# Projection weights split in quarter blocks, and half of an output projection moved into the ticks of differential attention

**Trace summary.** One profiled execution on the slowest core, in us unless ns is written; L12 is line 12 of the kernel. 1 busy time (PEld: TensorE's weight loads), 2 busy tenths in 40 slices (PEclk: granted clock), 3 DMA queues, 4 the chain that ended last, 5 costly groups with the idle time before them and its releaser, 6 DMA issues.

```text
span 2650.1 us, 43855 instructions
## 1 busy us (share of the span) xinstructions
PE 2550.9 (96%) x18387; PEld 2440.7 (92%) x18387; DVE 802.4 (30%) x1224; ACT 755.4 (29%) x900; POOL 836.1 (32%) x247
## 2 busy tenths in 40 slices
PE   7999999889899999999999999999997999999997
PEld 7999999888689999999999999998774799999997
DVE  3220222685552211224322022212225522112233
ACT  4221223123432212224322122312323432212233
POOL 3333333532123333333333333331110233333332
PEclk9999999999999999999999999999998999999998
DMA  4222213321112222222222221232225022222222
GB/s 153 79 81 95 88 62 109 63 80 65 50 70 92 71 74 93 73 79 80 96 79 76 94 76 66 103 127 77 74 73 165 38 80 86 71 97 80 75 72 73
DMA packets 67828, 220.84 MB, mean 83 GB/s; under 512 B 13894, under 2 KB 33222, under 8 KB 52106
## 3 DMA queue, kind: packets, MB, share of 16 engines
q1 hardware_dynamic: 51104, 200.61, 21.8%
q10 hardware_dynamic: 16618, 18.69, 2.4%
HBM read 207.95 MB, written 11.33 MB: 83 GB/s over the span
## 4 chain that ended last, share of the span: by engine, by line
issue 53%; PE 32%; POOL 11%; DVE 2%; ACT 1%; POOLq 0%; DMA 0%; DVEq 0%; SPq 0%; ACTq 0%
POOL wl L597 11%; PE ps L661 9%; PE ps L663 9%; PE ps L662 9%; PE ps L1066 1%; PE ps L1023 0%; ACT wr L1259 0%; DMA raw<-in_up 0%; PE ps L845 0%; PE ps L777 0%; PE ps L1081 0%; PE ps L858 0%; POOL prod L613 0%; DVE rowB L1985 0%; POOLq L652 0%
## 5 line engine op out<-in xcount | busy, mean ns | idle before, releaser
L597 POOL TENSOR_TENSOR wl<-raw,wr 128x2048 fp32r<-128x2048 f32 (+3 forms) x206 | 808.7, 3927 | 1728.9 <-ACT wr L1259 1728.9
L661 PE MATMUL ps<-xr,wr 128*128 128x288 f32 x4096 | 1225.2, 299 | 44.9 <-POOL wl L597 32.8
L662 PE MATMUL ps<-xl,wr 128*128 128x288 f32 x4096 | 1222.9, 299 | 0.0
L663 PE MATMUL ps<-xr,wl 128*128 128x288 f32 x4096 | 1216.8, 297 | 0.0
L661 PEld LDWEIGHTS ps<-xr,wr 128*128 128x128 f32 x4096 | 777.0, 190 | 53.6 <-issue 30.4
L662 PEld LDWEIGHTS ps<-xl,wr 128*128 128x128 f32 x4096 | 775.1, 189 | 1.1
L663 PEld LDWEIGHTS ps<-xr,wl 128*128 128x128 f32 x4096 | 775.8, 189 | 0.0
L1259 ACT ACTIVATE wr<-raw 128x2048 fp32r<-128x2048 f32 (+1 forms) x200 | 351.5, 1757 | 302.6 <-PE ps L663 267.1
L662 PE MATMUL ps<-hl,wr 128*128 128x288 f32 x1408 | 420.1, 298 | 0.0
L663 PE MATMUL ps<-hr,wl 128*128 128x288 f32 x1408 | 418.8, 297 | 0.0
L661 PE MATMUL ps<-hr,wr 128*128 128x288 f32 x1408 | 416.3, 296 | 0.0
(11 more groups left out here) (356 smaller groups left out, 1409.4 us busy)
## 6 DMA issues: line engine op xcount, KB each, us to landing
raw<-in_up SPq DMA_DIRECT2D x88, 1024.0 KB, 4.8
raw<-in_down SPq DMA_DIRECT2D x32, 768.0 KB, 4.4
raw<-in_mixin SPq DMA_DIRECT2D x24, 1024.0 KB, 4.8
raw<-in_down SPq DMA_DIRECT2D x32, 640.0 KB, 3.8
raw<-in_ple SPq DMA_DIRECT2D x16, 640.0 KB, 3.8
raw<-in_mixout SPq DMA_DIRECT2D x8, 1024.0 KB, 4.9
kring<-in_kc SPq DMA_DIRECT2D x16, 256.0 KB, 4.2
vring<-in_vc SPq DMA_DIRECT2D x16, 256.0 KB, 2.8
```

The costliest lines, as they stand in the source:

```text
L597: ins = e.tensor_tensor(wl[s][:, c], raw[s][:, c], wr[s][:, c].bitcast(F32), ALU.subtract)
L661: e.matmul(out, wrt, xrt, start=first, stop=False)
L662: e.matmul(out, wrt, xlt, start=False, stop=False)
L663: return e.matmul(out, wlt, xrt, start=False, stop=last)
```

**Old kernel.**

- time, median of 3: 2647.48 us
- the profiled execution, own time: 2651.95 us
- its span: 2650.1 us
- mean granted TensorE clock: 0.984
- TensorE busy: 2550.9 us (96%)
- GpSimd busy: 836.1 us (32%)
- VectorE busy: 802.4 us (30%)
- ScalarE busy: 755.4 us (29%)

**Computes.**

```python
def trunk(x, p, even_states, odd_past, W):
    h = x
    for l in range(DEPTH):                       # DEPTH = 2
        h = h + 0.5 * swiglu(rms_norm(h, W['ffn_norm1'][l]), W['ffn1_wi'][l], W['ffn1_wo'][l])
        hn = rms_norm(h, W['mix_norm'][l])
        mix, st = even_mixer(...) if l % 2 == 0 else odd_mixer(...)
        h = h + mix
        h = h + 0.5 * swiglu(rms_norm(h, W['ffn_norm2'][l]), W['ffn2_wi'][l], W['ffn2_wo'][l])
        gate = jax.nn.sigmoid(rms_norm(h, W['ple_norm'][l]) @ W['ple_wg'][l])
        h = h + gate * (p[l] @ W['ple_wp'][l])
    return rms_norm(h, W['final_norm']), ...

def even_mixer(hn, state, W, j):                 # layer 0
    a_val, a_gate, q, k, v, o, gates = jnp.split(hn @ W['ev_w_in'][j], SPLIT_EVEN, axis=-1)
    u = a_val * jax.nn.sigmoid(a_gate)
    full = jnp.concatenate([conv_buf, u], axis=1)
    c = depthwise convolution of full with 31 taps, plus bias; then layer norm and silu -> a_out
    h, C1, n1, m1 = mlstm_scan(...)              # 4 heads of 128
    mix = jnp.concatenate([a_out, sigmoid(o) * h], axis=-1) @ W['ev_w_out'][j]

def odd_mixer(hn, past, W, j, layer):            # layer 1
    # differential attention, 4 heads of 2 x 64, and stick-breaking attention, 8 heads of 64
    oc = diff_attention(...)                     # softmax(a) - lam * softmax(b), times v
    os_ = stick_breaking(...)
    oc = oc * lax.rsqrt(jnp.mean(oc * oc, axis=-1, keepdims=True) + 1e-6) * hg * (1.0 - lam_init)
    mix = jnp.concatenate([oc, os_], axis=-1) @ W['od_w_out'][j]
```

**Patch.** Seven things are done together:

- The zone of on-chip memory that holds the mixers' tensors and the feed-forward's `hr` and `hl` starts at a multiple of 64 bytes from `xr`, in place of 32.
- Each low part of a weight block is made by four instructions on a quarter of the columns each; before, only the first two blocks were. The semaphore still rises once, after the last.
- The tap products of the sample tokens come one to two blocks later in GpSimd's order, and VectorE sums them correspondingly later.
- The output projection of layer 1 becomes two of 4 input tiles each. `out_sb` (stick-breaking's half) is cut in 16 half tiles (12 matmuls, 288 tokens), one in each of ticks 4 to 19, all in bank 5, each added to `h` by VectorE; `out_diff` follows attention.
- For that, turned rows use bank 4 alone instead of banks 4 and 5, and the buffers `rows` and `rowsT` leave weight slot 1 for parts of `ok1` and `ov1`.
- The four sample jobs move from places 2, 6, 11 and 16 of the list of 20 to places 6, 10, 15 and 18, and one more tick is run on VectorE.
- Head 0's bias strip is loaded and masked by itself, the others' in tick 2; the stick-breaking outputs are split in ticks 0 to 2, two at a time.

The host packs `out_sb` and `out_diff` as the even layer's output weights are packed. Context lines are left out where they add nothing.

```diff
@@ -114,7 +114,8 @@
         else:
-            add(("out", l), "mixout", 4, 4, (KD, KD))
+            add("out_sb", "mixout", 4, 2, (TM,) * 4)
+            add("out_diff", "mixout", 6, 2, (TM,) * 4)
         ffn(2 * l + 1)
@@ -164,7 +165,7 @@
     tiny = sb("tiny", [P, 64])
-    ZONE = top[0]
+    ZONE = (top[0] - XR_AT + 63) // 64 * 64 + XR_AT
     vtmp = [hd, sq, tg, sg]
@@ -233,7 +234,9 @@
     ok = [sb(f"ok{i}", [P, TM, T], at=z) for i in range(2)]
+    ROWS_AT = z[0] - TM * T * 4
     ov = [sb(f"ov{i}", [P, ST, DA], at=z) for i in range(2)]
+    ROWST_AT = z[0] - ST * DA * 4
     qs = sb("qs", [P, HEADS, NB, 2, TB], at=z)
@@ -344,8 +347,15 @@
     SAMPLES = TM
-    MAPS = [(0, hh, 0, i) for hh in range(HEADS) for i in ((0, SAMPLES, 1, 2, 3) if hh else (0, 1, SAMPLES, 2, 3))]
+    MAPS = [(0, hh, 0, i) for hh in range(HEADS) for i in range(TM)]
+    for pair, u in enumerate((6, 10, 15, 18)):
+        MAPS.insert(u, (0, pair, 0, SAMPLES))
     N = len(MAPS)
+    def beside(u):
+        return max([m[1] for m in MAPS[:u] if m[3] != SAMPLES])
     SAMPLE_AT = [u for u, m in enumerate(MAPS) if m[3] == SAMPLES]
@@ -360,20 +370,28 @@
+    OUT_TICK = 4
+    OUT_BANK = 5
+    def out_piece(tick):
+        n = tick - OUT_TICK
+        return divmod(n, 2) if 0 <= n < 2 * KD else None
     def score_bank(u, c):
         kind, hh, c, i = MAPS[u]
-        return 6 + (hh + (i == SAMPLES)) % 2
+        return 6 + ((beside(u) + 1) if i == SAMPLES else hh) % 2
             e.wait_ge(S("values_done"), u - 3)
-        dst, b = rowsT[u % 4], 4 + u % 2
+        dst, b = rowsT[u % 4], 4
         w = width(u)
@@ -494,8 +512,9 @@
             e.wait_ge(S("tile_done"), done_at("v0", 3))
-            e.dma_start(strip[:], scratch[:, P - 1:P - 1 + P * (GL - 1)].rearrange("h (p x) -> p h x", x=GL - 1)[:, :, 0:SEQ]
-                        ).then_inc(S("strip_loaded"), 16)
+            by_row = scratch[:, P - 1:P - 1 + P * (GL - 1)].rearrange("h (p x) -> p h x", x=GL - 1)
+            e.dma_start(strip[:, 0, :], by_row[:, 0, 0:SEQ]).then_inc(S("first_strip"), 16)
+            e.dma_start(strip[:, 1:, :], by_row[:, 1:, 0:SEQ]).then_inc(S("strip_loaded"), 16)
             for hh in range(HEADS):
@@ -562,6 +581,8 @@
             for pair in range(PAIRS):
+                if pair == 2:
+                    load_pair(ph["out_diff"], 0)
                 if pair < 2:
@@ -569,14 +590,12 @@
                 load_cache(pair)
-            with e.Fori(1, p.nb // 2) as i:
-                load_pair(p, i)
             p = ph[name]
-            if name in ("qk0", "v0"):
+            if name in ("qk0", "v0", "out_diff"):
                 continue
-            if name == ("out", 1):
+            if name == "out_sb":
                 load_odd(p, ph["qk0"], ph["v0"])
@@ -588,7 +607,7 @@
-        def low_part(p, i, s, pieces=1):
+        def low_part(p, i, s, pieces=4):
@@ -597,7 +616,7 @@
-        def low_parts(p, i, pieces=1):
+        def low_parts(p, i, pieces=4):
             for s in range(2):
@@ -626,16 +645,16 @@
-        low_parts(ph[order[0]], 0, 4)
+        low_parts(ph[order[0]], 0)
         for name in order:
                     low_part(p, n // 2, n % 2)
-                    if name == "glu" and n:
-                        sample_taps(n - 1)
-                    if (name, n) == ("kv", 0):
-                        sample_taps(TM - 1)
+                    if name == "glu" and n >= 2:
+                        sample_taps(n - 2)
+                    if name == "kv" and n < 2:
+                        sample_taps(n + 2)
                 continue
@@ -1002,15 +1021,15 @@
             e.wait_ge(S("probs_done"), u + 1)
-            if u >= 2:
-                e.wait_ge(S("probsT_copied"), u - 1)
+            if u:
+                e.wait_ge(S("probsT_copied"), u)
             nblk = (w + P - 1) // P
                 if other is None:
-                    mm = e.transpose(ps[0:wb, 4 + u % 2, b * P:(b + 1) * P], src[:, b * P:b * P + wb], C("ident"))
+                    mm = e.transpose(ps[0:wb, 4, b * P:(b + 1) * P], src[:, b * P:b * P + wb], C("ident"))
                 else:
-                    mm = e.matmul(ps[0:wb, 4 + u % 2, b * 64:(b + 1) * 64], src[:, b * P:b * P + wb], other,
+                    mm = e.matmul(ps[0:wb, 4, b * 64:(b + 1) * 64], src[:, b * P:b * P + wb], other,
                                   start=True, stop=True)
@@ -1152,6 +1171,25 @@
+        def out_half(t, hf):
+            p = ph["out_sb"]
+            s, within = t // 4, t % 4
+            if (t, hf) == (0, 0):
+                e.wait_ge(S("mix_ready"), HEADS + HEADS)
+            if hf == 0:
+                if within == 0:
+                    e.wait_ge(S(f"w_split{s}"), p.n0 // 2 + 2)
+                e.wait_ge(S("tile_evacuated"), p.t0 + t + CR_EVAC)
+            else:
+                e.wait_ge(S("half_added"), t + 1)
+            x0, x1 = hf * HALF, (hf + 1) * HALF
+            for k in range(TM):
+                a, b = (within * TM + k) * P, (within * TM + k + 1) * P
+                mm = mm3(ps[:, OUT_BANK, 0:HALF], wr[s][:, a:b], wl[s][:, a:b],
+                         xr[:, k, x0:x1], xl[:, k, x0:x1], k == 0, k == TM - 1)
+            mm.then_inc(S("tile_done" if hf else "half_done"), 1)
         for tick in range(N + 5):
@@ -1184,6 +1222,8 @@
                                  ok[0][r, hh, 0:w], start=True, stop=True).then_inc(S("scores"), 1)
+            if out_piece(tick):
+                out_half(*out_piece(tick))
             if 3 <= tick < N + 3:
@@ -1194,9 +1234,9 @@
                     e.wait_ge(S(f"values_loaded{hh % 2}"), 16 * 2 * NPG * (hh // 2 + 1))
-                    if hh:
-                        e.wait_ge(S("attn_copied"), hh)
+                    e.wait_ge(S("attn_copied"), beside(u))
+                    if SAMPLE_AT.index(u) and beside(SAMPLE_AT[SAMPLE_AT.index(u) - 1]) == beside(u):
+                        e.wait_ge(S("sample_copied"), SAMPLE_AT.index(u))
                     for g in range(NPG + 1):
@@ -1205,9 +1245,9 @@
                 else:
-                    if i == 0 and hh:
-                        e.wait_ge(S("sample_copied"), hh)
+                    if i == 0 and hh >= 2:
+                        e.wait_ge(S("attn_copied"), hh - 1)
+                        e.wait_ge(S("sample_copied"), sum(v < u for v in SAMPLE_AT))
                     f = slice(hh * P, (hh + 1) * P)
@@ -1231,7 +1271,8 @@
-        gemm(("out", 1), xin(5), lambda tile, k: ("mix_ready", HEADS + k + 1) if tile == 0 else None)
+        gemm("out_diff", lambda tile, k: (xr[:, TM + k, :], xl[:, TM + k, :]),
+             lambda tile, k: ("mix_ready", HEADS + TM + k + 1) if tile == 0 else None)
         ffn(3, 6)
@@ -1667,6 +1708,7 @@
+        out_blocks = blocks("out_sb")
         for k in range(SB_TICKS):
@@ -1697,8 +1739,11 @@
                                  ).then_inc(S("attn_copied"), 1)
-            if 3 <= tick < 3 + HEADS:
-                mixed_high(tick - 3)
+            if tick < HEADS // 2:
+                mixed_high(2 * tick)
+                mixed_high(2 * tick + 1)
+            if tick in (2, OUT_TICK + KD):
+                next(out_blocks)
         for hh in range(HEADS):
@@ -1710,7 +1755,7 @@
-        out_phase(("out", 1), 6)
+        out_phase("out_diff", 6)
         e.wait_ge(S("kv_stored"), 32)
@@ -1831,8 +1876,14 @@
             step(e.memset(qbd[:], 0.0))
+            e.wait_ge(S("first_strip"), 16)
+            step(e.tensor_tensor(strip[:, 0, SEQ - P:SEQ], strip[:, 0, SEQ - P:SEQ], C("neg_incl"), ALU.add))
+            settle()
+        def later_tables():
             e.wait_ge(S("strip_loaded"), 16 * (1 + 4 * HEADS))
-            for hh in range(HEADS):
+            for hh in range(1, HEADS):
                 step(e.tensor_tensor(strip[:, hh, SEQ - P:SEQ], strip[:, hh, SEQ - P:SEQ], C("neg_incl"), ALU.add))
@@ -1959,9 +2010,9 @@
             e.wait_ge(S("u_ready"), 2 * j + 2)
+            if j >= 2:
+                sum_taps(j - 2)
             conv_taps(CONV_TAPS.get(("glu", j), 0))
-            if j:
-                sum_taps(j - 1)
@@ -2007,8 +2058,8 @@
                 normed(vtmp[t - 4][:], t % 2, done_at("kv", t))
-            if t == 1:
-                sum_taps(TM - 1)
+            if t in (1, 2):
+                sum_taps(TM - 3 + t)
             conv_taps(CONV_TAPS.get(("kv", t), 0))
@@ -2327,6 +2378,16 @@
+        def add_half(t, hf):
+            part = h[:, t, hf * HALF:(hf + 1) * HALF]
+            if hf:
+                e.wait_ge(S("tile_done"), done_at("out_sb", t))
+            else:
+                e.wait_ge(S("half_done"), t + 1)
+            e.tensor_tensor(part, ps[:, OUT_BANK, 0:HALF], part, ALU.add
+                            ).then_inc(S("tile_evacuated" if hf else "half_added"), 1)
         hg = tiny[:, 32:32 + HEADS]
@@ -2336,8 +2397,9 @@
         odd_tables()
+        e.wait_ge(S("kv_stored"), 32)
         sample_queries(0)
-        for tick in range(N + 5):
+        for tick in range(N + 6):
```

(21 more changed lines are left out.)

**Effect.** Faster: a run takes 1.2% less time than it did.

| | before | after |
|---|---|---|
| time, median | 2647.66 us (2645.49 to 2650.29, 4 runs) | 2614.2 us (2611.85 to 2618.51, 4 runs) |
| ratio | | 0.9875, 95% interval 0.9858 to 0.9892 |
| the profiled execution, own time | 2651.95 us | 2614.36 us |
| its span | 2650.1 us | 2612.2 us |
| mean granted clock | 0.984 | 0.987 |

The forecast was 2632 us with a range of 2620 to 2645.

A forecast was written before the change was run, and what follows sets the result against it. TensorE was taken to bound the kernel, busy 2550.9 of 2650.1 us. Attention's 10 and convolution's 5 us, with 0 for quarters and grid, gave 2647.5 - 10 - 5 = 2632.5; predicted 2632 us, 2620 to 2645 in 8 of 10 cases.

The forecast's parts named there:

- the new grid brings 0: Matmuls reading the moved zone: their products take 296 ns against 299 for xr, so the new address gains 0.
- VectorE is the next limit, 5 us: Convolution: tap products behind low parts remove most of TensorE's wait, but VectorE limits next, so 5 us gained.
- Attention: 140 becomes 129 us, a gain of 10: Differential attention through its output projection: later sample jobs and sixteen half tiles in ticks cut about 140 to about 129 us.
- at full clock that work is about 64 us: Differential attention, 84 us after the key wait: TensorE's 72.05 busy us at clock 0.88 would be about 64 at full clock.
- the idle time, forecast to shrink to 15 us or so: Differential attention and projection: start gap about 4 us, some 7 of holes, about 4 while heads are scaled.
- The exposed heads after the last tick: End of differential attention: about 4 us, because no stick-breaking products are left while heads are scaled.
- Quarters: 0: Low parts on GpSimd: splitting a subtraction adds instructions on an engine busy 32% of the time, so 0 gained.
- The strongest way to the other side: Half-tile adds and the single bank lengthen 20 ticks by 1 us each, VectorE eats convolution's gain: 2657 us; slower 0.05.

**Why the prediction was wrong.**

The direction was right, the size was not. The measured gain was 33.5 us against 15 forecast, and the step that failed worst was the dismissal of the new zone address.

**Main cause, and the step that failed: "the new grid brings 0".** The zone is the region that holds the activations of all down-projections, and of the up-projections of the second, third and fourth feed-forward; it moved by 32 bytes. The prediction compared mean durations of two groups of matmuls, 296 ns with activations from the zone and 299 ns from the other buffer, and concluded that the place of an operand does not matter. The reading failed twice. The second group was not one of the other buffer: the profile leaves buffer numbers out, and 2112 of its 4096 matmuls read the zone. And matmuls overlap, each lasting about 300 ns with the next starting 133 ns after it, so the rate is the distance from start to start. That was 134.4 ns for activations in the zone and 133.3 ns for those outside; after the move it is 132.2 ns in the zone. Moving only the zone, in the kernel before, took 2633.41 us against 2653.98: 21 us, ratio 0.9921 (0.9909 to 0.9934). The sum closes: 9378 matmuls of three feed-forwards at 2.2 ns make 21 us, and 1056 in the first one's down-projections at 1.1 ns another 1. This alone is more than the whole forecast. Moving it by 96 bytes instead, to a multiple of 128, gave 133.3 ns and 9 us. Within the whole change the second, third and fourth feed-forward became 6.9, 5.5 and 7.0 us shorter; with only the zone put back the changed kernel took 2629.05 us, 9 us more by ratios and 15 by spans. Its feed-forwards took 17.6 us longer, less than those 22, in part because the matmuls of the second then ran at 133.3 and not at 134.4 ns. Why the address matters stays open. The evidence for two rates was to be had before: in the fourth feed-forward TensorE was busy 100% at full clock, and counting matmuls there against a stretch that read the other buffer shows them.

**"VectorE is the next limit, 5 us" in the convolution stage.** That most of the wait for a low part would go was right; the limit behind it was not there, and the term was mis-sized. The stage became 13.9 us shorter, and with the old order of the taps put back it took 92.2 us in place of 77.5, the kernel 2636.39 us, by ratios 15 us more. The 8.4 us wait for a low part went whole. VectorE did not take the gain over: the wait for `kT` that follows shrank as well, from 6.6 to 3.7 us. TensorE's idle time in the stage fell from 15.2 to 3.7 us, which is 11.5. Its busy time fell from 75.4 to 73.0 us for the same 536 matmuls, as the granted clock, a mix of the levels of 1.2 and 2.4 GHz, rose from a mean of 0.92 to 0.98 once the pauses were gone. Together that is 13.9.

**"Attention: 140 becomes 129 us, a gain of 10".** The stage gained 7.7 us, but not for the reason given. With the attention part alone in the kernel before (half projection in the ticks, later sample jobs, one bank for turned rows, split strips) nothing was gained: 2653.62 against 2652.46 us, ratio 1.000 (0.9985 to 1.0015). One term that failed was "at full clock that work is about 64 us" in place of 72: of these 8 us came 0.8, as TensorE's busy time in the stage went from 132.7 only to 131.9 us, with the clock at 0.94 after 0.91, and with the attention part alone it rose to 134.4, at 0.91. The other was the idle time, forecast to shrink to 15 us or so: with this part alone it was 20.7 us against 21.0 before, and only with the quarters 14.0. The 9.8 us wait for keys became a 7.5 us wait for the first half tile's `xl`, with 3.1 us more for `h`, since the filler work needed operands from VectorE, which had the strips, the sample queries and the softmax of the first ticks to do first and was busy for 12.8 of 13 us there, 5.05 of them with one subtraction that is 0.75 us long elsewhere (next paragraph). The sum itself was loose as well: 140 less 129 is 11, and the 64 us come from a stretch that reached 3.8 us into the projection counted beside it. The exposed heads after the last tick cost 2.9 us, near the 4 forecast.

**"Quarters: 0".** The sum cannot be told from right, but the reason was wrong. With each low part made by one instruction again the kernel took 2614.11 us, ratio 0.9858 (0.9835 to 0.9881), the same as with quarters within the intervals. But they gave and took. In the first gated embedding, whose blocks last TensorE 8 us each (60 matmuls of 133 ns), four instructions of 0.88 us instead of one of 2.9 us made TensorE wait 6.7 us in place of 4.2, and the stage grew by 3.8 us; the first and third feed-forward grew by 1.3 us each. In attention they saved 8.5 us (154.4 to 145.9). The cause that the trace shows is VectorE, which stood still behind undivided low parts: a subtraction with both inputs in SBUF that met a GpSimd subtraction of 4.66 us took 5.05 us against 0.75, and 1.8 us at most with quarters. TensorE's waits for `xl` fell with it from 10.8 to 7.2 us and those for `h` from 3.9 to 2.6; how the rest of the 8.5 us divides was not worked out. The Trainium skill, "SBUF — State Buffer", section "Who interferes with whom", says that a VectorE instruction with two SBUF inputs contends with a GpSimd instruction that reads SBUF, and that the pair of ports they share is an exclusive lock. The trace agrees: 5.05 us, ending 0.6 us after GpSimd's instruction.

**The strongest way to the other side**, longer ticks from added VectorE work and a single bank for turned rows, came half true: without the quarters the attention part brought nothing, though it did not make the kernel slower. The single bank was not the cause: TensorE's waits for turned rows fell from 3.3 to 0.2 us. What took the place of the old waits was that for the half tiles' operands.

**What to carry to other kernels.**

For a kernel bound by a saturated TensorE, measure the distance from matmul to matmul for each buffer by itself, not the mean duration of a group, and try the places of the moving operand within 128 bytes: it is one constant, and here 32 bytes gave 0.8%. Put work that waits for a slow partner behind work that TensorE waits for in an engine's order, and cut a long GpSimd instruction where VectorE has to pass it with two SBUF inputs, but not where the low part itself is on TensorE's path. Filler for TensorE's holes only pays if its operands are ready when the hole opens.

**What the runs showed of the hardware.**

- The distance between back-to-back 128x128 by 288-column matmuls in `fp32r`, at full granted clock, has three levels that depend on where the activations start: 132.2 ns at 64 bytes past a multiple of 128, 133.3 ns at a multiple of 128, and 133.3 or 134.4 ns at 32 bytes past it. All rows of these buffers are multiples of 128 bytes apart, and the weight buffers start at multiples of 128. `xr`, which starts at a multiple of 128, ran at 133.3 ns in all kernels. Whether the place counts by itself or relative to that of the weights was not tried, nor was a start 96 bytes past a multiple of 128.
- The level at 32 bytes was not fixed by the address: 133.3 ns in the first feed-forward's down-projections and 134.4 ns in all later feed-forwards of the kernel before, and 133.3 ns in the second feed-forward of the changed kernel with only the zone put back. These held through whole feed-forwards; but in the latter kernel the last 480 down-projection matmuls of the first and of the third feed-forward went back and forth between the two levels, at steps of some 120 matmuls. What sets it is open.
- Under stick-breaking attention (1375 matmuls) the same program text took from 212.3 us (the change with only the zone put back) to 224.9 us (the change with only the old order of the taps), though none of the edits is in that stage. The granted clock goes with it, a mean of 1.00 in the first and 0.94 in the second; what lowers it there is open:

```profile
1759.00:1971.30 212.30, 204.98 (x1377) 164.97 (x1375) 48.99 (x66) 60.59 (x83) 35.56 (x28) 1.00 0.25 84
1761.50:1986.40 224.90, 217.44 (x1377) 173.99 (x1375) 49.08 (x66) 60.73 (x83) 35.54 (x28) 0.94 0.25 79
```

  So a difference of a few us between two single spans proves nothing there, and the 1.9 us by which that stage grew with the whole change is not taken for an effect.
- After a pause of 7.5 us in the kernel with the attention part alone, TensorE's 128x128 by 288-column matmuls started 240 ns apart, at the lower clock level, against 133 ns at the upper one.
- A low part of 2048 columns took 4.6 us on GpSimd as one instruction and 5.0 us as four when nothing was in its way.
